# A pitch of 520 bytes for the 128-column chunks of the split weights

### Which function is being tuned?

```python
def swiglu_ffn(h, w_in, w_out):                 # four of these, D_FF = 2816
    g, u = jnp.split(h @ w_in, 2, axis=-1)
    return (jax.nn.silu(g) * u) @ w_out

def _swiglu(x, w_in, w_out):                    # and four of these, D_FF_2 = 2816
    gate, up = jnp.split(x @ w_in, 2, axis=-1)
    return (jax.nn.silu(gate) * up) @ w_out

def short_conv_mixer(h, w_in, conv_w, w_out):   # layer 0 of block 1; nsa_mixer in layer 1
    b_gate, c_gate, u = jnp.split(h @ w_in, 3, axis=-1)
...
        z = xn @ w_in[l]                        # block 2: RWKV-7 and mLSTM branches
...
        h = h + u @ w_out[l]
```

### What was edited?

The three w_hi and the three w_lo tiles grow from 1024 to 8 x 130 = 1040 columns, and chunk k of a half begins at column 130 k instead of 128 k: 520 bytes apart instead of 512, so the eight chunks begin 0, 8, 16, ... 56 bytes past a multiple of 64. Two columns behind each chunk are never written or read. The copy and the subtraction that fill the slots write (and the subtraction reads) eight pieces of 128 columns; a moving operand of 512 columns becomes four pieces. Stationary operands remain one piece of 128 columns. Instructions, their order and their semaphores are as before.

```diff
+W_PITCH = P + 2
...
-        w_hi, w_lo = ([sb(f"w_{e}{i}", HALF, F32R) for i in range(SLOTS)] for e in ("hi", "lo"))
+        w_hi, w_lo = ([sb(f"w_{e}{i}", KC * W_PITCH, F32R) for i in range(SLOTS)] for e in ("hi", "lo"))
...
-        whi3, wlo3 = ([r[:, :].rearrange("p (k c) -> p k c", k=KC) for r in w] for w in (w_hi, w_lo))
+        whi3, wlo3 = ([r[:, :].rearrange("p (k c) -> p k c", k=KC)[:, :, 0:P] for r in w] for w in (w_hi, w_lo))
...
                 for b in range(4):
-                    t, c = slice(b // 2 * P, (b // 2 + 1) * P), slice(b % 2 * 512, (b % 2 + 1) * 512)
-                    ins = mm3(bank[b][:, :], a_hi[:, t], a_lo[:, t], w_hi[w][:, c], w_lo[w][:, c], start, stop)
+                    t, c = slice(b // 2 * P, (b // 2 + 1) * P), slice(b % 2 * 4, (b % 2 + 1) * 4)
+                    ins = mm3(bank[b][:, :], a_hi[:, t], a_lo[:, t], whi3[w][:, c], wlo3[w][:, c], start, stop)
...
-                fn(w_hi[q % SLOTS][:, :], ring[n % RING][:, c * HALF:(c + 1) * HALF], ACT.Copy).then_inc(hi_ready, 1)
+                fn(whi3[q % SLOTS], rings[n % RING][:, c], ACT.Copy).then_inc(hi_ready, 1)
...
-                tt(w_lo[q % SLOTS][:, :], ring[n % RING][:, c * HALF:(c + 1) * HALF], w_hi[q % SLOTS][:, :].bitcast(F32),
+                tt(wlo3[q % SLOTS], rings[n % RING][:, c], whi3[q % SLOTS].bitcast(F32),
                    ALU.subtract).then_inc(halves_left, 1)
```

More of the change, by code:

```diff
@@ L808, in wide @@
                     for kk in range(2):
-                        k, o = 2 * i + kk, slice(kk * 512, (kk + 1) * 512)
-                        ins = mm3(bank[b][:, :], hi3[:, k, ts], lo3[:, k, ts], w_hi[w][:, o], w_lo[w][:, o],
+                        k, o = 2 * i + kk, slice(kk * 4, (kk + 1) * 4)
+                        ins = mm3(bank[b][:, :], hi3[:, k, ts], lo3[:, k, ts], whi3[w][:, o], wlo3[w][:, o],
                                   k == 0, k == KC - 1)
@@ L929, in spread_half @@
                     for i in range(2):
-                        c = slice(i * 512, (i + 1) * 512)
-                        ins = mm3(bank[2 * t + i][:, :], hi3[:, j, ts], lo3[:, j, ts], w_hi[w][:, c], w_lo[w][:, c], j == 0, j == 7)
+                        c = slice(i * 4, (i + 1) * 4)
+                        ins = mm3(bank[2 * t + i][:, :], hi3[:, j, ts], lo3[:, j, ts], whi3[w][:, c], wlo3[w][:, c], j == 0, j == 7)
                         if j == 7 and 2 * t + i < 3:
@@ L2131, in lo_part @@
                     dve.wait_ge(hi_ready, q + 1)
-                o = slice(i * HALF // 2, (i + 1) * HALF // 2)
-                r = slice(c * HALF + i * HALF // 2, c * HALF + (i + 1) * HALF // 2)
-                ins = tt(w_lo[q % SLOTS][:, o], ring[n % RING][:, r], w_hi[q % SLOTS][:, o].bitcast(F32), ALU.subtract)
+                o = slice(i * KC // 2, (i + 1) * KC // 2)
+                ins = tt(wlo3[q % SLOTS][:, o], rings[n % RING][:, c, o], whi3[q % SLOTS][:, o].bitcast(F32), ALU.subtract)
                 if i:
```

### What does the profiler show before the change?

One profiled execution on the slowest core, in us unless ns is written; L12 is line 12 of the kernel. 1 busy time (PEld: TensorE's weight loads), 2 busy tenths in 40 slices (PEclk: granted clock), 3 DMA queues, 4 the chain that ended last, 5 costly groups with the idle time before them and its releaser, 6 DMA issues.

```text
span 2357.1 us, 44764 instructions
## 1 busy us (share of the span) xinstructions
PE 2296.6 (97%) x16568; PEld 2040.9 (87%) x16568; DVE 1750.5 (74%) x2782; ACT 1277.3 (54%) x1949; POOL 30.5 (1%) x71
## 2 busy tenths in 40 slices
PE   7999999999999999999999999999999999999998
PEld 7888988888888768888889998988888899989887
DVE  6898889887988777767667675766676676857666
ACT  5456464454445566446446573654464466646444
POOL 0000000000000000000000000000000000000000
PEclk9999999999999999999999999999999999999999
DMA  8897859977988315765555441555555554515553
GB/s 330 294 330 247 314 196 320 314 252 285 326 315 287 111 61 185 236 201 165 189 187 183 146 156 45 170 186 188 191 174 189 190 174 131 165 39 178 197 188 124
DMA packets 131445, 480.66 MB, mean 204 GB/s; under 512 B 14720, under 2 KB 14896, under 8 KB 130912
## 3 DMA queue, kind: packets, MB, share of 16 engines
q1 hardware_dynamic: 128448, 467.62, 58.4%
q0 software_dynamic: 2848, 10.93, 1.4%
HBM read 477.41 MB, written 1.07 MB: 203 GB/s over the span
## 4 chain that ended last, share of the span: by engine, by line
PE 85%; DVE 5%; ACT 4%; issue 3%; DMA 2%; SPq 0%; DVEq 0%; ACTq 0%; POOLq 0%; POOL 0%
PE bank L604 84%; DMA ring<-weights 2%; ACT work L1456 1%; ACT w_hi L1456 1%; PE bank L633 1%; DVE w_lo L2124 1%; DVE y L2158 1%; ACT h_split L1456 1%; DVE y L2314 1%; PE bank L1259 0%; DVE work L2557 0%; DVE x L2319 0%; ACT y L1456 0%; DVE x L2418 0%; PE bank L895 0%
## 5 line engine op out<-in xcount | busy, mean ns | idle before, releaser
L604 PE MATMUL bank<-h_split,w_hi 128*128 128x256 f32 (+1 forms) x5344 | 1148.9, 335 | 11.6 <-DVE h_split L2204 3.9
L2124 DVE TENSOR_TENSOR w_lo<-ring,w_hi 128x1024 fp32r<-128x1024 f32 x715 | 870.9, 1222 | 332.0 <-ACT w_hi L1456 330.7
L1456 ACT ACTIVATE w_hi<-ring 128x1024 fp32r<-128x1024 f32 x726 | 766.2, 1058 | 608.7 <-PE bank L604 506.1
L604 PEld LDWEIGHTS bank<-h_split,w_hi 128*128 128x128 f32 x5344 | 900.2, 191 | 102.2 <-issue 7.2
L604 PE MATMUL bank<-h_split,w_lo 128*128 128x256 f32 x3896 | 747.8, 283 | 0.5 <-DVE w_lo L2124 0.5
L604 PEld LDWEIGHTS bank<-h_split,w_lo 128*128 128x128 f32 x3896 | 612.1, 191 | 25.3 <-DVE w_lo L2124 0.9
L1456 ACT ACTIVATE work<-bank 128x512 f32<-128x512 f32 (+1 forms) x266 | 154.6, 586 | 323.2 <-PE bank L604 292.1
L604 PE MATMUL bank<-w_hi,act_hi 128*128 128x512 f32 x704 | 275.5, 391 | 0.2 <-DVE act_lo L2226 0.2
L604 PE MATMUL bank<-w_lo,act_hi 128*128 128x512 f32 x704 | 275.0, 391 | 0.0
L604 PE MATMUL bank<-w_hi,act_lo 128*128 128x512 f32 x704 | 274.0, 389 | 0.0
L2158 DVE CUSTOM_DVE_ANT_0 y<-ring,v_first 128x1024 f32<-128x1024 f32 x160 | 189.3, 1219 | 1.8 <-DMA ring<-weights 1.7
(11 more groups left out here) (227 smaller groups left out, 1558.7 us busy)
## 6 DMA issues: line engine op xcount, KB each, us to landing
ring<-weights SPq DMA_DIRECT2D x886, 512.0 KB, 4.9
work<-cmp POOLq DMA_DIRECT2D x8, 512.0 KB, 6.6
sq<-rows POOLq DMA_DIRECT2D x6, 512.0 KB, 7.3
work<-lora POOLq DMA_DIRECT2D x2, 1024.0 KB, 6.0
x<-x_in SPq DMA_DIRECT2D x1, 1024.0 KB, 5.7
out<-y SPq DMA_DIRECT2D x2, 512.0 KB, 2.6
const_sb<-consts POOLq DMA_DIRECT2D x1, 726.0 KB, 8.4
v_first<-c_in SPq DMA_DIRECT2D x1, 512.0 KB, 3.7
```

Source lines behind the costliest of these rows:

```text
L604: return nc.tensor.matmul(out, lhsT, rhs, start=start, stop=stop, skip_group_check=skip)
L1456: return nc.scalar.activation(out, in_, f, bias=bias, scale=scale, **kw)
L2124: tt(w_lo[q % SLOTS][:, :], ring[n % RING][:, c * HALF:(c + 1) * HALF], w_hi[q % SLOTS][:, :].bitcast(F32), ALU.subtract).then_inc(halves_ ...
```

### How long did it take before?

| | |
|---|---|
| median of 3 runs | 2358.82 us (2358.11 to 2360.41) |
| span of the profiled execution | 2357.1 us |
| TensorE matmul busy | 2296.6 us (97%), 16,568 matmuls |
| TensorE weight load busy | 2040.9 us (87%) |
| VectorE busy | 1750.5 us (74%) |
| ScalarE busy | 1277.3 us (54%) |
| chain of waits that ended last | PE 85%, DVE 5%, ACT 4%, issue 3%, DMA 2% |

### What was predicted before the run?

The prediction took TensorE to bound the kernel, busy 97% of the span. It summed 2358.8 us + 1 for the writers + 1 for joins in moving operands = 2361 us, range 2350 to 2384.

### Faster or slower?

New time over old: 1.0073, so slower.

The kernel after takes 2375.12 us (2374.89 to 2377.99, 4 runs) against 2358.47 us (2357.09 to 2360.41, 4 runs) for the kernel before: ratio 1.0073, 95% interval 1.0059 to 1.0087. It is 16.7 us slower, small but clear. The profiled span grew from 2357.1 to 2373.1 us, by 16.0 us.

A forecast was written before the change was run, and what follows sets the result against it.

The forecast's parts named there:

- the likeliest case: Whole kernel: the time stays the same, chance 0.52; the point forecast was 2361 us.
- TensorE bounds the kernel: Where the change acts: TensorE is busy 97% of the span, at a granted clock of 2.4 GHz.
- the writers' eight pieces cost nothing at the end: w_hi copy and w_lo subtraction: growth falls inside idle time, 0 to 2 us on the end.
- the 8 ns set aside for a subtraction: w_lo subtraction: seven joins between chunks at 1.2 ns each, 6 us over 715 subtractions, inside 332 us of slack.
- which tile is read doesn't show, I expect the same pace with a pitch of 520 bytes: TensorE's 512-column matmuls: moving w averages 391 ns, moving h_split 392, so the pace should not change.
- 1 us for joins in the moving operands: TensorE: moving operands now in four pieces add about 1 us to the kernel time.
- TensorE's term: TensorE's matmuls: same pace as before, plus about 1 us for joins in moving operands.
- The 384 bytes by which later tiles move: Tiles behind the weight slots: their place shifts by 384 bytes a partition; listed as altered, no time given.
- The strongest way to the slower side: FFN moving operands: 8 ns at each of three joins, 2112 matmuls, 51 us, time 2410 us; slower had chance 0.31.
- The way to the faster side: TensorE operand reads meeting at equal offsets: half a nanosecond less on some 12,000 matmuls, 6 us, 2353 us; faster 0.17.

### Why the range held and the likeliest case did not

The main cause: the change alters how far TensorE's moving operands lie from its stationary ones. Before, all these distances were multiples of 256 bytes, and rows of 512-column matmuls settled at one start per 226.6 ns. The change breaks this twice, by wider weight slots (a pitch of 520 bytes, slots 4160 bytes apart) and by moving every tile allocated behind them by 384 bytes, and matmuls that move 512 columns of the weights w past act_hi or act_lo, as the second layer of an FFN does, then stand 234.8 ns apart in the mean instead of 227.8. Either break is enough: with only an unused tile of 384 bytes behind the old slots the kernel took 2373.3 us against 2357.4; with the wider slots kept and the later tiles 512 bytes on it took 2378.1 against 2358.8. With 384 bytes ahead of all operands, so that no distance changed, it took 2359.2 against 2358.8. The change itself took 2375.1 against 2358.5.

- The forecast was 2361 us within 2350 to 2384, with 0.52 for no change and 0.31 for slower. 2375.1 us lies in the range, on the slower side; the likeliest case, no change, did not come. That the range held is luck as far as the mechanism goes: no sum in the forecast leads to its upper end, and the cause that came was not among those it priced.
- That TensorE bounds the kernel held. Its start-to-start distances grew by 16.0 us in all and the span by 16.0 us.
- That the writers' eight pieces cost nothing at the end held. The subtraction went from 1222 to 1224 ns and the copy from 1058 to 1061, less than the 8 ns set aside for a subtraction, and both engines still idled for hundreds of microseconds. With the slots interleaved, so that the writers write eight aligned pieces, the kernel took 2356.3 us against 2357.4.
- The step that failed is "which tile is read doesn't show, I expect the same pace with a pitch of 520 bytes". It argued from two groups of equal mean duration, 391 and 392 ns. But in both the two operands lay a multiple of 256 bytes apart, so their equality could not show what another distance does. The pace was put at no change, with 1 us for joins in the moving operands; TensorE's term measured 16.0: +14.4 and +2.9 us where 512 columns of w move, +6.2 us where 512 columns of h_split move, and -7.0 us on 256-column matmuls.
- The 384 bytes by which later tiles move were listed among the effects and then given no price. By themselves they cost 15.9 us, nearly the whole loss.
- The strongest way to the slower side was the wrong one: a cost for each join in a moving operand, 2410 us. With the three slots interleaved in one tile, so that moving operands are in four pieces on multiples of 512 bytes, matmuls that move w past act ran at 227.8 ns, as without pieces.
- The way to the faster side, two reads that meet at equal offsets, was right in kind for one group. The 256-column matmuls did quicken, from 119.5 to 118.3 ns, and the loss elsewhere covered it. Whether reads that meet are the reason, no run shows. Kept apart from the loss, with the pitch only in w_lo halves, nearly all of them stationary, and all tiles aligned, the gain stands: 2349.8 us against 2358.8, ratio 0.9958 (0.9944 to 0.9972).

How it looks in time: first TensorE's timeline of the kernel before in the second layer of an FFN, two starts that lie 17 matmuls apart.

```profile
1101.16 0.39 PE L604 MATMUL bank<-w_hi,act_hi 128*128 128x512 f32 x1
...
1105.01 0.39 PE L604 MATMUL bank<-w_hi,act_lo 128*128 128x512 f32 x1
```

That is 3.85 / 17 = 226.5 ns each. Now the same layer with the 384 bytes alone, two starts 12 matmuls apart.

```profile
1108.93 0.39 PE L649 MATMUL bank<-w_hi,act_hi 128*128 128x512 f32 x1
...
1111.72 0.39 PE L649 MATMUL bank<-w_hi,act_hi 128*128 128x512 f32 x1
```

That is 2.79 / 12 = 232.5 ns. And the kernel after, two starts 22 matmuls apart.

```profile
1000.02 0.40 PE L605 MATMUL bank<-w_lo,act_hi 128*128 128x512 f32 x1
...
1005.18 0.39 PE L605 MATMUL bank<-w_hi,act_lo 128*128 128x512 f32 x1
```

That is 5.16 / 22 = 234.5 ns. No wait stands in front of any of them, and no instruction was added.

### What carries over to other kernels?

Padding a tile moves every tile allocated behind it, and where TensorE runs without gaps a 384-byte move alone cost 0.7% here: price a change of layout together with the displacement, and run the displacement alone as a control. Read the distances from start to start by operand pair, not busy shares or mean durations: with h_split and act moved by 64 bytes the time was equal (2358.3 us) although 15 us had come and 13 had gone. And a layout may be good for one kind of matmul and bad for another, so give each role its own.

### What did the runs show of the hardware?

The pace of float32r matmuls hung on the distance between moving and stationary operands. By the bytes that h_split and act were moved against the old slots:

```
moved by                     h_split 512   256 columns   w 512 past act   time, us
0 (before)                      229.3         119.5          227.8         2358.5
256                             229.3         119.5          227.8         2359.5
512                             229.3         119.5          227.8         2358.7
384 (slots moved too)           229.3         119.5          227.8         2359.2
64                              229.4         117.0          233.2         2358.3
384                             232.8         118.9          232.3         2373.3
```

256 and 512 act like 0, and 64 and 384 do not; so the pace fits a period of 256 bytes: 64 is no period, and neither is 128, since 384 is a multiple of it. Other moves were not tried. A matmul's pace also depends on those ahead of it. In the kernel before, the means in a row of h_split past w_hi after a 256-column group are 233.5, 235.7, 228.4, 232.4, 230.9 and then 226.6 to 226.7 ns; with 384 bytes a row past act never settles but repeats 240.8, 232.5, 230.8, 231.7, 228.3, 230.0, 232.5 every seven matmuls; with 64 bytes it alternates between 231 and 236 ns, and a group of eight 256-column matmuls takes 0.907 or 0.944 us, where it took 0.952. What inside the chip does this, no run shows, nor whether the stationary operand that counts is the one in use or the one that is loaded for the next matmul.

The granted clock is 1.00, that is 2.4 GHz, in the stretches shown, and a settled row of 512-column matmuls runs at 226.6 ns each. The Trainium skill, TensorE: Matmul & The Clock Gate, section "Back-to-back issue gap", gives N / 2.4 + 2.5 ns for an isolated warm matmul of N columns, 215.8 ns at 512 as an estimate from it, and 131 ns as a sustained figure at 512 columns. These traces agree with neither: no settled row of 512 columns is under 226.5 ns. The Trainium skill, SBUF — State Buffer, section "SBUF: two separate sides", says that on the engines' side only the port pair of VectorE and GpSimd contends. The runs agree in so far as other engines' work made little difference (228.6 to 230.0 ns); but TensorE's pace still changed by up to 8 ns a matmul (227.8 to 235.6) with the distance between its own two operands.

One thing was not tried. With h_split moved by 64 bytes and act left at a multiple of 256, the sums above suggest 819.6 us instead of 834.5 for the 256-column matmuls, at 2 us more for w past h_split: some 13 us less than before, an estimate.
